# Attention output with an even and an odd head issued in turn on the two column halves of TensorE

### What is the reference?

```python
p = jax.nn.softmax(sc, axis=-1)
return jnp.einsum("bhqk,bhkd->bhqd", p.astype(vh.dtype), vh)    # forgetting
...
p = jax.nn.softmax(jnp.concatenate([sc, sink], axis=-1), axis=-1)[..., :-1]
o = jnp.einsum("bnhgqk,bnkhd->bnqhgd", p.astype(v.dtype), vv)   # banded
...
p = jax.nn.softmax(s, axis=-1)
return jnp.einsum('bhqk,bkhd->bqhd', p.astype(vb.dtype), vb)    # relative position
```

### What was edited?

For the three softmax mixers the output matmuls are no longer issued for an even head on its own. In the iteration of the odd head both are issued: for each of the three matmuls, first the even head's and then the odd head's. Waits and counts follow: one wait for the odd head's `prob_t`, the wait for a free bank in the odd head's iteration, and `o_made` raised by 2 at the end of the pair. The mLSTM branch has the same work as before.

```diff
                     j = i - 3
-                    if j >= 0:
+                    if j >= 0 and (m == MLSTM or j % 2):
                         pe.wait_ge(prob_t_made, n - 3 + 1)
                         seg = lambda g: prob_t[j % 2][:, g * P:(g + 1) * P]
                         if m == MLSTM:
...
-                            ins = nc.tensor.matmul(bank[:, P:S], seg(2), v(1), start=False, stop=True)
+                            nc.tensor.matmul(bank[:, P:S], seg(2), v(1), start=False, stop=True)\
+                                .then_inc(o_made, 1)
                         else:
-                            if j >= 4 and j % 2 == 0:
+                            if j >= 5:
                                 pe.wait_ge(o_lo_made, O_PAIR0[m] + j // 2 - 1)
-                            c0 = (j // 4 if m == SWA else j) * DH
-                            r = slice(64 * (j % 2), 64 * (j % 2) + 64)
-                            v = lambda kt_: vt[:, kt_, c0:c0 + DH]
-                            bank = ps[r, 6 + (j // 2) % 2, :]
-                            nc.tensor.matmul(bank[:, 0:P], v(0), seg(0), start=True, stop=True)
-                            nc.tensor.matmul(bank[:, P:S], v(0), seg(1), start=True, stop=False)
-                            ins = nc.tensor.matmul(bank[:, P:S], v(1), seg(2), start=False, stop=True)
-                        ins.then_inc(o_made, 1)
+                            for g, kt_ in enumerate((0, 0, 1)):
+                                for h in (j - 1, j):
+                                    c0 = (h // 4 if m == SWA else h) * DH
+                                    cols = slice(P * (g > 0), P * (g > 0) + P)
+                                    ins = nc.tensor.matmul(ps[64 * (h % 2):64 * (h % 2) + 64, 6 + (j // 2) % 2, cols],
+                                                           vt[:, kt_, c0:c0 + DH], prob_t[h % 2][:, g * P:(g + 1) * P],
+                                                           start=g < 2, stop=g != 1)
+                            ins.then_inc(o_made, 2)
```

### What did one profiled run look like?

How to read it: one execution, slowest core, us unless ns; L and a number is a source line. 1 busy time by engine, 2 the same in 40 slices (tenths; PEclk the granted TensorE clock), 3 DMA queues, 4 the chain that set the end, 5 groups by cost and what they waited for, 6 DMA issues and landing times.

```text
span 1784.8 us, 24334 instructions
## 1 busy us (share of the span) xinstructions
PE 1666.9 (93%) x9424; PEld 1443.4 (81%) x9424; DVE 1073.9 (60%) x1312; ACT 831.2 (47%) x1018; POOL 137.5 (8%) x99
## 2 busy tenths in 40 slices
PE   6999796799998999799989997988999989999998
PEld 6888695688887888699778886976888879878887
DVE  5566678666666666645565666455665653546665
ACT  4444534455445444434454444354544444544544
POOL 6000270300001000100010001001000010010000
PEclk9999896899999999889999998899999999999999
DMA  7555441265555556444155553444655554136552
GB/s 248 191 188 191 162 134 33 73 203 172 188 196 174 172 188 206 145 144 142 50 177 187 182 195 130 150 134 130 201 174 183 196 177 150 40 117 201 177 188 95
DMA packets 197255, 284.89 MB, mean 160 GB/s; under 512 B 8816, under 2 KB 149136, under 8 KB 197184
## 3 DMA queue, kind: packets, MB, share of 16 engines
q1 hardware_dynamic: 193488, 271.09, 46.3%
q0 software_dynamic: 3552, 12.28, 2.1%
q10 hardware_dynamic: 144, 0.52, 0.1%
HBM read 282.81 MB, written 1.05 MB: 159 GB/s over the span
## 4 chain that ended last, share of the span: by engine, by line
PE 85%; DVE 9%; ACT 4%; issue 2%; DMA 0%; DVEq 0%; POOL 0%; POOLq 0%; ACTq 0%
PE ps L1395 48%; PE ps L1467 20%; PE ps L1469 10%; DVE mx L1166 3%; PE ps L1416 1%; DVE x_res L1003 1%; PE ps L1631 1%; PE ps L1687 1%; DVE xn L999 1%; ACT shared L862 1%; DVE xn L1015 1%; PE ps L1675 1%; DVE xn L1018 1%; DMA gain<-in_norm_g_dram 0%; ACT junk L679 0%
## 5 line engine op out<-in xcount | busy, mean ns | idle before, releaser
L977 DVE TENSOR_TENSOR w_lo<-raw,w_hi 128x2048 fp32r<-128x2048 f32 x238 | 544.7, 2291 | 405.7 <-ACT w_hi L644 405.6
L644 ACT CAST w_hi<-raw 128x2048 fp32r<-128x2048 f32 x257 | 489.0, 1905 | 138.2 <-PE ps L1395 96.4
L1467 PE MATMUL ps<-xt,w_hi 128*128 128x512 f32 x1536 | 544.1, 398 | 0.0
L1469 PE MATMUL ps<-xt,w_lo 128*128 128x256 f32 x1536 | 431.2, 281 | 0.0
L1467 PEld LDWEIGHTS ps<-xt,w_hi 128*128 128x128 f32 x1536 | 288.6, 188 | 71.3
L1395 PE MATMUL ps<-xt,w_hi 128*128 128x256 f32 x1616 | 297.9, 287 | 6.4 <-POOL w_lo L585 3.8
L1469 PEld LDWEIGHTS ps<-xt,w_lo 128*128 128x128 f32 x1536 | 290.0, 189 | 1.9
L1395 PE MATMUL ps<-w_hi,xt 128*128 128x512 f32 (+1 forms) x736 | 250.3, 424 | 17.9 <-DVE xt L1036 5.9
L1395 PEld LDWEIGHTS ps<-xt,w_hi 128*128 128x128 f32 x1616 | 256.7, 195 | 8.0 <-issue 6.5
L1395 PE MATMUL ps<-xt,w_lo 128*128 128x256 f32 x808 | 230.7, 286 | 0.0
L1395 PE MATMUL ps<-w_hi,ht_hi 128*128 128x512 f32 x528 | 207.2, 392 | 0.0
(11 more groups left out here) (214 smaller groups left out, 1414.8 us busy)
## 6 DMA issues: line engine op xcount, KB each, us to landing
raw<-in_ffn_w_gate_dram SPq DMA_DIRECT2D x132, 512.0 KB, 3.9
raw<-in_ffn_w_up_dram SPq DMA_DIRECT2D x132, 512.0 KB, 4.9
raw<-in_ffn_w_down_dram SPq DMA_DIRECT2D x132, 512.0 KB, 4.2
raw<-in_fox_w_in_dram SPq DMA_DIRECT2D x24, 512.0 KB, 4.5
raw<-in_a_w_in_dram SPq DMA_DIRECT2D x24, 512.0 KB, 4.5
raw<-in_w_kv_dram SPq DMA_DIRECT2D x16, 512.0 KB, 5.5
raw<-in_ab_w_in_dram SPq DMA_DIRECT2D x14, 512.0 KB, 4.6
gain<-in_norm_g_dram POOLq DMA_DIRECT2D x12, 512.0 KB, 4.1
```

The source lines that it names most:

```text
L644: nc.scalar.copy(w_hi[slot][:, :], raw[slot][:, :]).then_inc(hi_made, 1)
L977: nc.vector.tensor_tensor(w_lo[slot][:, :], raw[slot][:, :], w_hi[slot][:, :].bitcast(F32), ALU.subtract).then_inc(lo_made, 1)
L1467: nc.tensor.matmul(ps[:, GU_LOOP + b, :], w_hi[slot][:, cols], xt[:, kb, :], start=kb == 0, stop=False)
L1469: ins = nc.tensor.matmul(ps[:, GU_LOOP + b, 0:S], w_lo[slot][:, cols], xt_hi[:, kb, :], start=False, stop=kb == KB - 1)
```

### How long did it take before?

| | us |
|---|---|
| time, median of 3 | 1785.01 |
| lowest and highest | 1784.13, 1786.94 |
| span of the profiled execution | 1784.8 |
| TensorE busy over the span | 1666.9 |
| VectorE busy, ScalarE busy | 1073.9, 831.2 |

### What was predicted before the run?

It took the banded mixer as waiting for ScalarE's copies, the forgetting one as chain bound, the relative-position one as TensorE bound; 0, about 0 and 1.6 to 2.8 us saved gave -2 us: 1783 us, range 1778.5 to 1791.

### Did it help?

About level: a run takes 0.29% less time than it did.

| | before | after |
|---|---|---|
| time, median | 1784.31 us (11 runs) | 1778.73 us (11 runs) |
| lowest and highest | 1779.85, 1786.94 | 1777.10, 1783.05 |
| span of the profiled execution | 1784.8 | 1779.4 |

The ratio is 0.9971, with a 95% interval of 0.9961 to 0.9981: faster by 0.29%, about 5.2 us (3.4 to 7.0).

A forecast was written before the change was run, and what follows sets the result against it.

The forecast's parts named there:

- the sum: Whole kernel: banded nothing, forgetting about 0, relative-position 1.6 to 2.8 us less, together -2 us.
- The halves run at once, perhaps incompletely: Output matmuls on two column halves: overlap expected, so a relative-position pair's six take about 0.80 to 0.95 us.
- A relative-position pair goes from 5.54 to about 5.2 to 5.35 us, 1.6 to 2.8 us in all: Relative-position mixer, TensorE bound: 0.2 to 0.35 us less per pair, by 8 pairs; one iteration stops at about 2.42 us.
- About 0 in the forgetting mixer: Forgetting mixer, 8 pairs: the unchanged chain to ScalarE's copy binds, so TensorE's shorter iteration becomes an equally longer wait.
- Nothing in the banded mixer: Banded mixer: TensorE busy 25.6 of 34 us and waiting for ScalarE's copies, so no change was counted.
- The way to the other side: Halves not overlapping: 5.2 us more in forgetting, 2.4 us in relative-position mixer, about 1792.5 us; chance of slower 0.30.

### Why was the prediction right on the direction and too small in size?

The predicted time was 1783 us, 2 us less than before, with a range of 1778.5 to 1791 us; the kernel takes 1778.73 us, 5.2 us less by the ratio (3.4 to 7.0). The direction and the range held; the sum did not. The time lies 0.2 us above the range's lower end, and it is luck that it is no further off: gains of 3.3 us and a loss of 2.4 us that the sum had at nothing stand against each other.

**The main cause.** Two float32 matmuls on different column halves of the array run at once, when issued in turn: six take 0.81 us from the first to the next transposes, as three did alone (0.80 us). That pays where TensorE sets the pace. With the relative-position mixer alone paired the kernel took 1780.85 us against 1784.73 us before, 3.9 us less, and that stage went from 224.9 to 221.1 us. With all pairs issued in the odd head's iteration but the heads one after the other, six matmuls took 1.07 us and a relative-position pair 5.34 us, against 5.08 us in turn and 5.53 us before. So 0.26 of the 0.45 us a pair are the alternation's, and 0.19 us come with both heads issued together in either order. The kernel with the heads one after the other took 1787.07 us, more than before; that excess is not the order's, as it lies in the banded stage, which loses in either order.

**"The halves run at once, perhaps incompletely": right.** The predicted 0.80 to 0.95 us for six matmuls was 0.81 us. The Trainium skill, page "TensorEngine Tiling (Array Packing)", section "Key Properties", says that tiles work independently and can load weights and multiply in parallel; the 0.81 us agree. The same section says that a change of the tiling mode drains the array. The first transposes after an output part agree with that: their weight loads follow an idle 0.17 us before and after the change, and without an output part ahead of them there is no such gap.

**"A relative-position pair goes from 5.54 to about 5.2 to 5.35 us, 1.6 to 2.8 us in all": too small.** A pair takes 5.08 us. It is 2.63 us from the outputs (1542.22) to the last scores of the next head (1544.85), and 2.45 us from there by maxima, exponentials and copy to the next outputs (1547.30). I had set a whole iteration of 2.77 us against the chain's 2.42 us, and so counted the 0.15 us between scores and outputs twice. I had also left out the loop's ends: between the loop's start and the first of its eight casts of outputs the changed kernel gains 1.0 us, and from the sixth cast to the last 0.55 us, beside 0.46 us in each of the five pairs in between. The stage gives 3.9 us.

**"About 0 in the forgetting mixer": right for the pairs, wrong for the stage.** Its chain is the bound, and TensorE's freed time became a wait of 1.04 us per pair. The pairs went from 4.80 us on average to 4.70 us, and up to the last cast the loop is 0.5 us shorter. Every second pair was 0.2 us longer before; what made it so is not shown. The stage is 1.8 us shorter, and 1.3 us of that lie behind the loop, where the granted clock was at 1.2 GHz from 904.0 to 907.4 us instead of from 902.0 to 908.8 us. The stage has no less time at 1.2 GHz for that, 6.8 us in both kernels: TensorE now waited 2.03 us ahead of the last pair's outputs, where it had waited 1.08 us, the clock stood at 1.2 GHz from 873.3 to 876.7 us, and the loop took 0.74 us more from the sixth of its eight casts to the last.

The mLSTM stage, whose code is the same, is another 1.5 us shorter in the four traces with the forgetting mixer paired in turn, and in none of the four others. It too has as much time at 1.2 GHz in both kernels, 34.1 us, but TensorE is busy in 26.8 us of it instead of 28.7 us. A period at 1.2 GHz that holds waits of TensorE grew from 10.2 to 13.7 us, and the next one, in which TensorE is busy throughout, shrank from 10.2 to 6.8 us. I had priced no clock. With the forgetting mixer alone paired the kernel took 1781.91 us against 1784.06 us (ratio 0.9977 to 1.0000), less than the 3.3 us of the two stages but within its interval. That the pairing moves the clock's edges there is an association of eight traces; what makes it do so is open.

**"Nothing in the banded mixer": wrong.** It costs time. Paired alone it made the kernel 3.1 us slower (1787.11 against 1784.06 us, ratio 1.0018). Its loop does end earlier on TensorE: the cast of the last outputs comes 136.5 us into the stage, against 137.6 to 138.6 us without the pairing. But with the even head's outputs gone from the next-to-last iteration, the last transposes and ScalarE's copy come earlier, and so does ScalarE's cast of the next weight piece, which stands ahead of its cast of the last outputs. GpSimd's split of that piece then starts at 313.3 instead of 316.0 us, while VectorE still has taps to do in front of its last subtraction, and eight taps take 7.49 instead of 3.25 us, one of them alone 4.72 us. The subtraction starts 5.73 us after ScalarE's cast of the last outputs, where it started 0.41 us after it before, and TensorE waits 6.27 us for it instead of 0.99 us. With ScalarE's two casts exchanged the taps took 3.25 us again, TensorE waited 2.70 us, and the stage fell from 224.3 to 221.5 us. That is about what it takes without the pairing (220.9 to 221.9 us), so the pairing is worth nothing there even then, and the step failed on the cost that it had at nothing. The Trainium skill, page "SBUF — State Buffer", section "SBUF: two separate sides", describes a pair of ports that VectorE and GpSimd share as an exclusive lock for a whole instruction, also for a VectorE operation with two SBUF inputs when GpSimd's reads SBUF. The taps and the split are of that kind, and the 4.24 us that the taps lose are close to the split's 4.53 us. The subtraction, with one input in PSUM, was not held: it took 0.42 us beside the split in the kernel before.

**The sum.** By the traces -3.9, -1.8, -1.5 and +2.4 us, with -0.65 us in the first 177 us, which the change does not touch, come to -5.4 us, and the two spans differ by 5.4 us. The executions scatter by more than half as much: a stretch ahead of the forgetting loop took 124.4 us in six traces and 121.2 us in two, with 23.9 and 17.1 us of it at 1.2 GHz, and with no relation to the change. The three mixers paired alone gave -3.9, -2.2 and +3.1 us, together -3.0 us; that differs from the measured 5.2 us by no more than the intervals of the four comparisons allow.

**The way to the other side, "the halves do not overlap, 1792.5 us", did not occur.** The nearest to it, the heads in a row, kept a part of the overlap and took 1787 us.

### What carries over to other kernels?

Issue independent matmuls that use half of the array's columns in turn, one per half; two heads' outputs then cost the time of one (0.81 us), and one after the other they don't (1.07 us). Before counting the gain, find the chain that will bind next, by adding up its own steps instead of whole iterations; in the forgetting mixer it took nearly all. And look at what becomes earlier: a weight cast that ran ahead let GpSimd's split onto VectorE's last work before a wait of TensorE, and cost that stage 2.4 to 3.3 us, and the order of two casts gave 2.8 us back there. Last, compare the time at the lower clock only where TensorE is busy in it: two stages got shorter with as much time at 1.2 GHz as before.

### What did the runs show of the hardware that I had not expected?

- Matmuls of two heads on different column halves overlap for part of their time even when three of one are issued ahead of three of the other: 1.07 us for six, against 0.80 us for three and 0.81 us for six in turn.
- A GpSimd subtraction over 128 x 2048 elements (4.53 us) held up VectorE's taps, which have two SBUF inputs, by 4.24 us, and beside the same subtraction a VectorE subtraction with one input in PSUM took its usual 0.42 us.
- A mixer changed in its loop was followed by a stage of unchanged code that was 1.5 us shorter, in each of the four traces with that change. The stage had 34.1 us at 1.2 GHz as before, but TensorE was busy in 26.8 us of them instead of 28.7 us.
